# A hybrid pool and S5 encoder step on one core: matmuls moved in the mixers' stage and in the gate and w_out stage, last stores on two queues

## The chip, the cores and the metric

One Trainium2 chip (trn2), one of its eight cores. The metric is the device time of one execution in microseconds (us); lower is better. The kernel is written by hand for the five engines of the core: TensorE (PE), VectorE (DVE), ScalarE (ACT), GpSimd (POOL) and SyncE (SP), which here only issues DMAs.

## The reference, cut to what matters

The program runs one layer of an encoder over a prompt of 2048 frames (one stream) and over 16 new frames of each of 8 running streams, model width 1024, all in f32. The part that the change touches is the first third of the layer and one product over the memory tokens:

```
h = rmsnorm(x); z = h @ w_in                       # 1024 -> 1024
y_pool = pool_mixer(z[..., :512])                  # 4 groups of 128 channels, windows 2, 4, 8, 16
y_ssm  = s5_mixer(z[..., 512:])                    # 32 groups of 16 channels, 64 complex states each
mk, mv = rmsnorm(mem) @ w_k, rmsnorm(mem) @ w_v    # 256 memory tokens -> 1024
x = x + concat([y_pool, y_ssm]) @ w_out            # then cross-attention and the MLP

pool_mixer: pooled = window_mean(u, w) - u;  y = (pooled @ w_pool[g]) * pool_scale
s5_mixer:   y = gelu(S5 scan over the positions of u, plus d_skip * u)
            y = y * sigmoid(y @ w_glu + b_glu)
```

The outputs are the two streams' activations, the new memory keys and values, the last 15 pooling inputs and the last S5 states.

## The kernel before

The program goes stage by stage; between stages all engines meet at a barrier, and tensors go through scratch tensors in HBM (`scr[...]`). Two stages are touched.

**The mixers' stage** (`mixers_memory_and_pools`, L719 on). Positions are cut into 16 steps j inside 128 chunks, so that an S5 group is a product over the 16 steps of a chunk plus a scan over the chunks. TensorE runs five kinds of work in an order written out by hand (L1154 to L1222):

- `injection(q)`, q = 0 to 15, one for each pair of groups: 8 small matmuls into `inj` (L1127). ScalarE copies each out (L911).
- `output(g)`, g = 0 to 31, one for each group: 3 matmuls with `toep` (L1143, L1145) and 4 with `outm`, which use 64 of the rows (L1147). ScalarE takes each out through a GELU (L917). They need `states(Q)` of their quarter (8 groups), a scan on VectorE (L1014 to L1045).
- memory slices n = 0 to 31 (`memory_slices`, L1104): two matmuls of 128x512 each, over a ring of four weight slices that GpSimd loads (L890). Eight slices are a pass (k or v, first or second half of the columns); ScalarE copies the pass out and stores it (`memory_pass`, L929 to L934), and the next pass needs its banks.
- `turn_keys(n)`, n = 0 to 3 (L1116): four transposes of the keys; ScalarE copies and stores them (`keys`, L941), each after the store of the one before has landed.
- `pool_product(s, i)`, s = 0 to 7, i = 0 to 3 (L1161): one matmul of 128x256 or 128x288. s counts halves of the four pooling groups. `windows(s)` on VectorE (L1047 to L1073) makes its input in the one buffer `pooled`, so it can write only when the four products of s-1 are done, and the products of s wait for it. ScalarE scales each out (`scaled`, L952, L953) and stores after the fourth.

On the profile a matmul of f32 shows as two records, so an output is 14 records, an injection 16, a slice 4.

VectorE's order is states 0, windows 0, windows 1, states 1, windows 2, windows 3, states 2, windows 4, states 3, windows 5, 6, 7. SP's queue is in program order too, and a wait in it holds all that is behind: `load_ext(3)` (waits for windows 1), `load_outm(3)`, `load_inj(6)`, the 16 stores of the first quarter's outputs (L827), `load_inj(7)`, and so on. At the end come the stores of the last quarter, and then the six stores of the states and pooling rows (L874 to L878), which wait for ScalarE's last copies (L993 to L998).

The order on TensorE before: injections 0 to 7 with slices 4 to 11; outputs 0 to 7 with slices 12 to 15 and the products of s = 0; injections 8 to 15 with slices 16 to 23 and the products of s = 1 and 2; outputs 8 to 15 with slices 24 to 31 and the products of s = 3 and 4; outputs 16 to 27 with the products of s = 5 to 7; outputs 28 to 31 alone.

**The gate and w_out stage** (`gate_and_output_projection`, L1224 on). It runs over 17 tiles t of 128 rows, `multiply(t)` (48 products in three parts, L81 to L83, into `acc`), and `turn(t - 1)` transposes the normed tile before (L1502). Every second tile needs one more block i of gated values: `gate_products(i)` does four groups m of 12 matmuls of 128x272 into `glu`, which has two banks; group m = 2 needs the bank that ScalarE's sigmoid of group m = 0 has read (L1353), and VectorE multiplies (L1417). The products of blocks 0 to 2 stand ahead of the loop, those of blocks 3 to 7 behind `turn(t - 1)` of t = 1, 3, 5, 7, 9:

```
for t in range(1, TILES):
    multiply(t)
    turn(t - 1)
    if t % 2 and t // 2 + 3 < NB:
        gate_products(t // 2 + 3)
```

ScalarE's order in tile t is: source halves of t + 2 (which wait for `multiply(t)`), the square of t, the copy of the transposed tile t - 1, and then the gates (`gates`) or, on even tiles, the high half of the next block (`block_half`).

## Time and profile before

| what | value |
|---|---|
| median of 3 runs | 3010.23 us (3007.88 to 3012.19) |
| the profiled execution's own time | 3009.01 us |
| its span, first to last instruction | 3007.2 us |
| PE busy in it | 2799.4 us, 93% of the span |
| DVE, ACT, POOL busy | 1317.9, 803.0, 88.2 us |
| mean granted clock of TensorE | 0.953 |

The profile is of one execution. A granted clock of 1.00 means that TensorE runs at 2.4 GHz, and 0.50 at 1.2 GHz; numbers between are means over a stretch. "Idle before" is the time in which an engine did nothing before an instruction, with what released it. Busy time of PE is from pipelined records, so a busy PE may still be slow. The mixers' stage lies at about 257 to 507 us of the span, the gate and w_out stage at about 507 to 801 us.

### The profile page before, as it was taken

To read this page: it belongs to the slowest core of one execution; us is meant where nothing else is said; L and a number is where in the kernel's file an instruction comes from. 1 tells how busy PE (TensorE), PEld (TensorE's weight loads), DVE (VectorE), ACT (ScalarE), POOL (GpSimd) and SP (SyncE) were. 2 spreads that over 40 slices of the span, in tenths; PEclk is the share of its full clock that TensorE was granted. 3 is DMA by queue.
4 is the path that set the end of the run, shared out by engine and by line. 5 is a ranking of instruction groups with operands and counts; after the bars stand their busy time and mean duration, and the time that the engine had idled before them with its cause. 6 is when DMAs were issued, how large, how long until landed. Compare 5 with 4: busy or idle time off the path is not lost.

```text
span 3007.2 us, 37608 instructions
## 1 busy us (share of the span) xinstructions
PE 2799.4 (93%) x14679; PEld 2456.5 (82%) x14679; DVE 1317.9 (44%) x2139; ACT 803.0 (27%) x1612; POOL 88.2 (3%) x197
## 2 busy tenths in 40 slices
PE   7998996999799699799699999999999999999997
PEld 7986565878589687688599999999998999999996
DVE  5872371332310364322444444444456544444444
ACT  4221222322321254322322222222224222222221
POOL 0003100000000000000000000000000000000000
PEclk9998975999899799899799999999999999999999
DMA  5346865343532453445611111111125111111101
GB/s 165 120 131 188 245 162 147 112 145 119 197 102 63 187 158 137 161 178 185 238 42 43 42 42 42 44 40 52 32 77 182 57 42 42 56 42 43 55 28 57
DMA packets 227977, 315.48 MB, mean 105 GB/s; under 512 B 72093, under 2 KB 166877, under 8 KB 227548
## 3 DMA queue, kind: packets, MB, share of 16 engines
q1 hardware_dynamic: 204268, 292.23, 29.6%
q0 software_dynamic: 4736, 13.11, 1.4%
q10 hardware_dynamic: 18864, 8.65, 1.0%
q8 instruction: 73, 1.20, 0.2%
q14 instruction: 36, 0.29, 0.0%
HBM read 219.93 MB, written 94.01 MB: 104 GB/s over the span
## 4 chain that ended last, share of the span: by engine, by line
PE 48%; DVE 1%; DMA 1%; POOL 0%; SPq 0%; issue 0%; ACT 0%; POOLq 0%; DVEq 0%; ACTq 0%
PE s_ps_up L83 8%; PE s_ps_up L81 8%; PE s_ps_up L82 8%; PE s_ps_dn L82 8%; PE s_ps_dn L83 8%; PE s_ps_dn L81 8%; DMA s_xs<-scr_h 1%; DVE s_xs L2501 1%; DMA s_up_raw<-in_w_up_dram 0%; DVE s_xs L2487 0%; POOL s_stat L2370 0%; SPq L2335 0%; DMA s_dn_raw<-scr_h 0%; DVE s_up_lo L2459 0%; DVE s_h_lo L2492 0%
## 5 line engine op out<-in xcount | busy, mean ns | idle before, releaser
L81 PE MATMUL s_ps_up<-s_h_hi,s_up_hi 128*128 128x384 f32 (+1 forms) x1536 | 501.8, 327 | 21.8 <-DVE s_h_lo L2537 21.8
L83 PE MATMUL s_ps_up<-s_h_hi,s_up_lo 128*128 128x384 f32 (+1 forms) x1536 | 501.6, 327 | 0.0
L82 PE MATMUL s_ps_up<-s_h_lo,s_up_hi 128*128 128x384 f32 (+1 forms) x1536 | 501.3, 326 | 0.0
L2487 DVE TENSOR_TENSOR s_xs<-s_xs,s_ps_dn 128x1024 f32<-128x1024 f32 x272 | 331.7, 1221 | 322.9 <-PE s_ps_dn L83 322.9
L81 PE MATMUL s_ps_dn<-s_dn_hi,s_a_hi 128*128 128x512 f32 x1088 | 425.4, 391 | 7.9 <-DVE s_xs L2487 7.9
L83 PE MATMUL s_ps_dn<-s_dn_hi,s_a_lo 128*128 128x512 f32 x1088 | 426.5, 392 | 0.0
L82 PE MATMUL s_ps_dn<-s_dn_lo,s_a_hi 128*128 128x512 f32 x1088 | 426.5, 392 | 0.0
L2397 ACT ACTIVATE s_r<-s_ps_up 128x384 f32<-128x384 f32 (+1 forms) x192 | 90.7, 474 | 1085.9 <-PE s_ps_up L83 1085.9
L81 PEld LDWEIGHTS s_ps_up<-s_h_hi,s_up_hi 128*128 128x128 f32 x1536 | 290.1, 189 | 25.9 <-issue 22.2
L2472 DVE SCALAR_TENSOR_TENSOR s_r<-s_ps_up,s_r 128x384 f32<-128x384 f32 (+1 forms) x192 | 102.2, 534 | 439.9 <-ACT s_r L2397 439.8
L82 PEld LDWEIGHTS s_ps_up<-s_h_lo,s_up_hi 128*128 128x128 f32 x1536 | 290.1, 189 | 3.7
L83 PEld LDWEIGHTS s_ps_up<-s_h_hi,s_up_lo 128*128 128x128 f32 x1536 | 289.9, 189 | 0.0
L81 PEld LDWEIGHTS s_ps_dn<-s_dn_hi,s_a_hi 128*128 128x128 f32 x1088 | 205.3, 189 | 50.0 <-DVE s_xs L2487 9.5
L83 PEld LDWEIGHTS s_ps_dn<-s_dn_hi,s_a_lo 128*128 128x128 f32 x1088 | 205.1, 188 | 43.2
L82 PEld LDWEIGHTS s_ps_dn<-s_dn_lo,s_a_hi 128*128 128x128 f32 x1088 | 205.2, 189 | 40.7
L81 PE MATMUL s_ps_acc<-s_w_hi,s_s_hi 128*128 128x512 f32 x544 | 217.3, 399 | 13.7 <-DVE s_w_lo L1678 13.7
L83 PE MATMUL s_ps_acc<-s_w_hi,s_s_lo 128*128 128x512 f32 x544 | 214.7, 395 | 0.0
L82 PE MATMUL s_ps_acc<-s_w_lo,s_s_hi 128*128 128x512 f32 x544 | 214.6, 394 | 0.0
L81 PEld LDWEIGHTS s_ps_acc<-s_w_hi,s_s_hi 128*128 128x128 f32 x544 | 103.1, 190 | 36.3 <-issue 12.2
L81 PE MATMUL s_ps_acc<-s_h,s_w_hi 128*128 128x384 f32 (+1 forms) x320 | 115.0, 359 | 17.0 <-DVE s_w_lo L1823 17.0
L83 PEld LDWEIGHTS s_ps_acc<-s_w_hi,s_s_lo 128*128 128x128 f32 x544 | 102.8, 189 | 23.4
L82 PEld LDWEIGHTS s_ps_acc<-s_w_lo,s_s_hi 128*128 128x128 f32 x544 | 103.2, 190 | 21.9
(333 smaller groups left out, 3997.3 us busy)
## 6 DMA issues: line engine op xcount, KB each, us to landing
s_up_raw<-in_w_up_dram SPq DMA_DIRECT2D x32, 1024.0 KB, 5.5
s_dn_raw<-in_w_down_dram SPq DMA_DIRECT2D x32, 1024.0 KB, 4.9
scr_x<-s_x SPq DMA_DIRECT2D x34, 512.0 KB, 2.6
scr_h<-s_ht SPq DMA_DIRECT2D x34, 512.0 KB, 3.0
s_x<-in_x_prompt_dram SPq DMA_DIRECT2D x32, 512.0 KB, 4.3
s_t_in<-scr_h SPq DMA_DIRECT2D x17, 512.0 KB, 4.6
s_s<-scr_o SPq DMA_DIRECT2D x17, 512.0 KB, 4.5
s_x<-scr_x SPq DMA_DIRECT2D x17, 512.0 KB, 5.2
```

What stands on the lines that cost most here:

```text
L81: nc.tensor.matmul(out, w_hi, x_hi, start=first, stop=False)
L82: nc.tensor.matmul(out, w_hi, x_lo, start=False, stop=False)
L83: return nc.tensor.matmul(out, w_lo, x_hi, start=False, stop=last)
L2397: nc.scalar.activation(r[:, f, 0:at.wide], up_ps[:, 2 * at.side + f, 0:at.wide], ACT.Relu).then_inc(relu_ok, 1)
L2472: nc.vector.scalar_tensor_tensor(rf, up_ps[:, 2 * at.side + f, 0:at.wide], 0.0, rf, ALU.max, ALU.mult).then_inc(sq_ok, 1)
L2487: nc.vector.tensor_tensor(xs[:, t], xs[:, t], dn_ps[:, bank].rearrange("p a n -> p (a n)"), ALU.add).then_inc(sum_ok, 1)
L2501: nc.vector.scalar_tensor_tensor(xs[:, t], xs[:, t], stat[:, 2, t:t + 1], g_last[:], ALU.mult, ALU.mult).then_inc(y_ok, 1)
```

## The change

**In the mixers' stage** the order on TensorE is another one, and ScalarE's follows it. Slices stand behind every second injection only (slices 4 to 7 with injections 1, 3, 5, 7; slices 12 to 15 with injections 9, 11, 13, 15), behind every second of the outputs 0 to 7 (8 to 11), and behind two of three outputs from 8 on (16 to 31, the last behind output 30). The products of s = 0 stay with outputs 4 to 7; those of s = 1 stand with injections 12 to 15; those of s = 2 to 7 behind outputs 8 to 31, one each, and ahead of that output's slice. The transposes of the keys stand behind outputs 0, 1, 8 and 9. Half of the last quarter's 16 stores goes from SP's queue to ScalarE's, ahead of ScalarE's last copies. VectorE's order and SP's order of loads are unchanged.

**In the gate and w_out stage** the products of blocks 3 to 7 stand inside `multiply(t)`, between k = 3 and k = 4, for the same odd t. The ring of block values `v` has four places in place of three, block 3 is loaded ahead of the loop (ahead of half the loads of w_out), and the high and low half of block i are made a tile earlier.

No instruction is added or taken away on any engine but waits; the numbers of matmuls, activations and DMAs are the same.

```diff
@@ -777,9 +777,22 @@
+        def slice_with_injection(q):
+            return 4 + q // 2 if q < 8 and q % 2 else 8 + q // 2 if q % 2 else None
+        def slice_with_output(g):
+            return 8 + g // 2 if g < 8 and g % 2 else 16 + (g - 8) // 3 * 2 + (g - 8) % 3 if g >= 8 and (g - 8) % 3 < 2 else None
+        def pooled_with_output(g):
+            return (0, g - 4) if 4 <= g < 8 else (g // 4, g % 4) if g >= 8 else None
@@ -823,7 +836,7 @@
                 def store_outputs(Q):
-                    for j in range(STEP):
+                    for j in range(STEP if Q < 3 else STEP // 2):
...
@@ -957,38 +971,28 @@  (ScalarE)
-                injections(0, 4)
+                injections(0, 8)
                 memory_pass(0)
-                keys(0)
-                keys(1)
-                injections(4, 8)
                 act.wait_ge(scale_in, 16)
...
+                for g in range(GROUPS):
+                    if g == QG:
+                        for q in range(8, 16):
+                            injections(q, q + 1)
+                            if q >= 12:
+                                scaled(1, q - 12)
+                        memory_pass(1)
                     outputs(g, g + 1)
...
+                    if g in (0, 1, 8, 9):
+                        keys(g if g < 2 else g - 6)
+                    if (at := pooled_with_output(g)) is not None:
+                        scaled(*at)
+                    if slice_with_output(g) in (23, 31):
+                        memory_pass(slice_with_output(g) // KD)
+                act.dma_start(scr["c"][STEP, :, 0:4].rearrange("p m n -> p (m n)"), pst_own[:].rearrange("p m j b -> p (m j b)")).then_inc(pool_st, 16)
+                for j in range(STEP // 2, STEP):
+                    act.wait_ge(out_ok, GROUPS)
+                    act.dma_start(scr["y"].rearrange("m (g h) j c -> m h g j c", h=SG)[3][:, :, j],
+                                  u[SG * (j % 8):SG * (j % 8) + SG, j // 8, 3 * QG:4 * QG]).then_inc(late_st, 16)
                 act.wait_ge(tail_tr, 1)
@@ -1172,43 +1176,25 @@  (TensorE)
...
+                injections(0, 8)
+                for g in range(GROUPS):
+                    if g == QG:
+                        injections(8, 16)
                     output(g)
...
+                    if g in (0, 1, 8, 9):
+                        turn_keys(g if g < 2 else g - 6)
+                    if (at := pooled_with_output(g)) is not None:
+                        pool_product(*at)
+                    if (n := slice_with_output(g)) is not None:
+                        memory_slices(n, n + 1)
@@ -1233,7 +1219,7 @@
-        VR = 3
+        VR = 4
@@ -1308,6 +1294,7 @@  (SP)
                 load_block(2)
+                load_block(3)
                 for k in range(4, KD):
@@ -1394,14 +1381,17 @@  (ScalarE; VectorE's the same with gated(...))
                 gates(2)
+                block_half(3)
                 for t in range(TILES):
+                    if t % 2 and t // 2 + 3 < NB:
+                        gates(t // 2 + 3)
                     if t + 2 < TILES:
                         source_halves(t + 2)
                     square(t)
                     if t:
                         take_normed(t - 1)
-                    if t // 2 + 3 < NB:
-                        block_half(t // 2 + 3) if t % 2 == 0 else gates(t // 2 + 3)
+                    if t % 2 and t // 2 + 4 < NB:
+                        block_half(t // 2 + 4)
@@ -1486,6 +1479,8 @@  (TensorE)
                     for k in range(KD):
+                        if k == 4 and t % 2 and t // 2 + 3 < NB:
+                            gate_products(t // 2 + 3)
...
                 for t in range(1, TILES):
                     multiply(t)
                     turn(t - 1)
-                    if t % 2 and t // 2 + 3 < NB:
-                        gate_products(t // 2 + 3)
```

How the rows stand on TensorE around output 21, before. Rows with `s_ps_out` are outputs, with `s_ps_pool` a pool product, with `s_ps_kv` a memory slice:

```order
L1161 MATMUL s_ps_pool<-s_pooled,s_wp 128x288
L1143 MATMUL s_ps_out<-s_u,s_toep 128x136
L1147 MATMUL s_ps_out<-s_ha,s_outm 128x136 x2
L1143 MATMUL s_ps_out<-s_u,s_toep 128x136
L1145 MATMUL s_ps_out<-s_u,s_toep 128x136
L1147 MATMUL s_ps_out<-s_ha,s_outm 128x136 x2
L1161 MATMUL s_ps_pool<-s_pooled,s_wp 128x288
```

And in the change, from the product behind output 20, the first of s = 5, on:

```order
L1165 MATMUL s_ps_pool<-s_pooled,s_wp 128x288
L1108 MATMUL s_ps_kv<-s_wring,memT 128x512 x2
L1147 MATMUL s_ps_out<-s_u,s_toep 128x136
L1151 MATMUL s_ps_out<-s_ha,s_outm 128x136 x2
L1147 MATMUL s_ps_out<-s_u,s_toep 128x136
L1149 MATMUL s_ps_out<-s_u,s_toep 128x136
L1151 MATMUL s_ps_out<-s_ha,s_outm 128x136 x2
L1165 MATMUL s_ps_pool<-s_pooled,s_wp 128x288
```

Slice 24, which stood behind output 8 before, now stands behind the product of output 20.

TensorE in the w_out stage, around `turn(0)`, before. `s_ps_acc` is `multiply(1)`, `s_ps_glu` the first gate products of block 3:

```order
L83 MATMUL s_ps_acc<-s_w_hi,s_s_lo 128x512
L1502 MATMUL s_ps_tr<-s_ident,s_xn 128x128 x8
L81 MATMUL s_ps_glu<-s_g_hi,s_glu_hi 128x272
L82 MATMUL s_ps_glu<-s_g_lo,s_glu_hi 128x272
L83 MATMUL s_ps_glu<-s_g_hi,s_glu_lo 128x272
```

And in the change, where the same products begin inside `multiply(1)`:

```order
L83 MATMUL s_ps_acc<-s_w_hi,s_s_lo 128x512
L81 MATMUL s_ps_glu<-s_g_hi,s_glu_hi 128x272
L82 MATMUL s_ps_glu<-s_g_lo,s_glu_hi 128x272
L83 MATMUL s_ps_glu<-s_g_hi,s_glu_lo 128x272
```

The gate products now have the second half of `multiply(1)` behind them, and the transposes come after that.

ScalarE at the end of the mixers' stage in the change, from the memory pass's stores on:

```order
L946 DMA out_new_mem_v_dram<-s_kv 128x2x512
L948 DMA scr_v<-s_kv 256x1x512
L931 ACTIVATE s_u<-s_ps_out 128x2x136
L966 ACTIVATE s_pst_own<-s_ps_pool,s_scale 128x32
L967 ACTIVATE s_pst<-s_ps_pool,s_scale 128x256
L970 DMA scr_c<-s_pst 128x16x64
L991 DMA scr_c<-s_pst_own 128x512
L994 DMA scr_y<-s_u 16x8x136 x8
L997 ACTIVATE s_hist<-s_ps_kv 120x512
```

Before, only L991 and the last GELUs stood ahead of the row on `s_hist`; the memory pass and the last scaled products were over by then.

## Rows read from the trace of the kernel before

**Rows 1.** The page: the granted clock in 40 slices of the span.

```profile
PEclk9998975999899799899799999999999999999999
```

**Rows 2.** Windows: us, PE, PEld, DVE, ACT, POOL busy, PEclk, DMA share, GB/s.

```profile
309.00:337.00 28.00, 28.00 (x139) 19.48 (x139) 0.00 (x0) 5.88 (x12) 2.35 (x5) 1.00 0.70 194
375.00:415.00 40.00, 39.43 (x177) 26.25 (x175) 38.05 (x87) 10.21 (x25) 2.73 (x5) 1.00 0.56 151
416.00:495.00 79.00, 78.87 (x245) 60.44 (x246) 18.54 (x16) 13.83 (x37) 0.00 (x0) 0.50 0.51 114
```

**Rows 3.** Timeline of PE around output 10: start, us, line, tiles.

```profile
386.93 1.98 PE L1104 MATMUL s_ps_kv<-s_wring,memT 128*128 128x512 f32 x4
388.75 0.65 PE L1161 MATMUL s_ps_pool<-s_pooled,s_wp 128*128 128x288 f32 x2
389.24 0.40 PE L1143 MATMUL s_ps_out<-s_u,s_toep 128*128 128x136 f32 x2
...
391.54 0.70 PE L1104 MATMUL s_ps_kv<-s_wring,memT 128*128 128x512 f32 x1
```

**Rows 4.** Timeline of PE behind output 16, the first product of s = 5.

```profile
416.13 1.32 PE L1161 MATMUL s_ps_pool<-s_pooled,s_wp 128*128 128x288 f32 x2 [1.70 <-DVE s_pooled L1072]
417.25 0.66 PE L1143 MATMUL s_ps_out<-s_u,s_toep 128*128 128x136 f32 x2
...
421.45 0.85 PE L1161 MATMUL s_ps_pool<-s_pooled,s_wp 128*128 128x288 f32 x1
```

**Rows 5.** Timeline of PE and windows where slice 22 ran.

```profile
367.92 3.71 PE L1104 MATMUL s_ps_kv<-s_wring,memT 128*128 128x512 f32 x4
371.47 0.60 PE L1161 MATMUL s_ps_pool<-s_pooled,s_wp 128*128 128x256 f32 x2
...
368.00:371.00 3.00, 3.00 (x4) 1.44 (x5) 0.00 (x0) 0.40 (x1) 0.00 (x0) 0.50 1.20 258
371.00:375.00 4.00, 4.00 (x24) 2.06 (x23) 0.00 (x0) 0.87 (x2) 0.55 (x1) 0.95 1.09 238
```

**Rows 6.** Timeline of PE: injections 6 and 7, output 0; key transposes by form.

```profile
302.99 1.20 PE L1127 MATMUL s_ps_inj<-s_u,s_injT 128*64 128x136 f32 x16
...
308.98 0.39 PE L1143 MATMUL s_ps_out<-s_u,s_toep 128*128 128x136 f32 x2
...
L1116 PE MATMUL s_ps_misc<-s_ident,s_kv 128*128 128x128 f32 x16 | 3.0, 320 | 1.2 <-ACT s_kv L929 1.2
```

**Rows 7.** Timeline of SP's queue and of PE around injection 14.

```profile
347.09 11.44 SPq L827 DMA_DIRECT2D scr_y<-s_u  x16
358.57 0.46 SPq L797 DMA_DIRECT2D s_injT<-scr_injT  x1
...
365.88 2.11 PE L1127 MATMUL s_ps_inj<-s_u,s_injT 128*64 128x136 f32 x16 [1.99 <-issue]
```

**Rows 8.** Timeline of DVE: windows 3 after its products of s = 2, end of windows 5.

```profile
375.64 1.36 DVE L1069 TENSOR_TENSOR s_pooled<-s_sums 128x1152 f32<-128x1152 f32 x1 [17.08 <-PE s_ps_pool L1161]
...
414.72 1.36 DVE L1072 SCALAR_TENSOR_TENSOR s_pooled<-s_pooled,s_ext 128x1152 f32<-128x1152 f32 x1
```

**Rows 9.** End of the mixers' stage: ACT's queue, PE, and SP's queue.

```profile
414.35 1.72 ACTq L932 DMA_DIRECT2D out_new_mem_v_dram<-s_kv  x1
...
491.42 1.27 PE L1147 MATMUL s_ps_out<-s_ha,s_outm 64*128 64x136 f32 x4
...
500.65 0.44 SPq L874 DMA_DIRECT2D out_new_ssm_re_s_dram<-s_last  x1
...
507.32 0.42 SPq L1303 DMA_DIRECT2D s_x<-in_w_glu_dram  x1
```

**Rows 10.** Gate and w_out stage: PE's waits, its timeline, and windows of PE alone.

```profile
PE s_ps_glu L81 <- ACT s_gate L1353: 14.0, 7, 2.7
...
571.50 0.39 PE L81 MATMUL s_ps_glu<-s_g_hi,s_glu_hi 128*128 128x272 f32 x1 [1.95 <-ACT s_gate L1353]
...
573.00:576.00 3.00, 3.00 (x15) 0.50 0.95 306
```

More of the change, by code:

```diff
@@ L1461, in _ @@
                 gated(2)
+                block_half(3)
                 for t in range(TILES):
+                    if t % 2 and t // 2 + 3 < NB:
+                        gated(t // 2 + 3)
                     if t + 2 < TILES:
```

77 lines of the change are left out of this document (12 added, 65 removed).

## Prediction

> **What bounds the kernel now.** I read the clock line of the page first [rows 1]: a digit is 75 us, and in the seventh (451 to 526 us) it is 5. The windows [rows 2] say what that is. From 375 to 415 us PE is busy 39.43 of 40 us at clock 1.00; from 416 to 495 us it is busy 78.87 of 79 us at 0.50, which is 1.2 in place of 2.4 GHz. TensorE bounds the mixers' stage in both, but from output 16 on every cycle costs double. The timeline of PE then gives prices at either level. At full clock [rows 3] a slice takes 388.75 - 386.93 = 1.82 us, a pool product 0.49, an output 391.54 - 389.24 = 2.30. At half clock [rows 4, 5] a product takes 417.25 - 416.13 = 1.12, an output 421.45 - 417.25 = 4.20, a slice 371.47 - 367.92 = 3.55. The clock fell when PE had waited 1.70 us for windows 5 [rows 4], and no slice was left to run. It rose at about 371 us, when PE had run a slice through: 0.50 up to 371, 0.95 from there [rows 5]. In the w_out stage PE is bound by its own work except for waits on the sigmoid: 14.0 us in 7 waits [rows 10], five of them behind the tiles in the loop, 1.95 us in the one shown.
>
> **The change, up to output 8.** VectorE and the loads set this part. Injection 6 ran at 302.99 and output 0 at 308.98 [rows 6], with slices 10 and 11 between them; now there is one slice, 1.8 us less. Injection 6 waits for its load, which SP's queue paces as before and which by the DMA view landed at 301.9; PE came to it 1 us later, for it had slices 7 to 9 to run. So output 0 comes 2.8 us earlier. The keys' transposes move behind outputs 0 and 1 and cost 3.0 us / 4 = 0.75 each at most [rows 6], 1.2 together. The last product of s = 0 stood behind slice 15, now it stands ahead of slice 11: 1.8 us. So it is done 2.8 - 1.2 + 1.8 = 3.4 us earlier. It frees windows 1, windows 1 frees load_ext(3), and behind that in SP's queue stand load_inj(6), the 16 stores (11.44 us) and load_inj(7) at 358.57; injection 14 waited for this load until 365.88 [rows 7]. All of it moves by 3.4 us, to 362.5. Behind injection 14 ran 9.5 us up to output 8 (375.4), with two slices, now with one: about 7.4 us, for the clock is low after the wait. **Output 8 starts at 369.9, 5.5 us earlier, but with 8 slices and 4 products more still to run than before.** PE waits longer for loads 2, 6 and 7 in this stretch, since slices that covered these waits have gone; that is in the times above.
>
> **Output 8 to the end of output 31.** Up to the last product of s = 2 (behind output 11) PE runs 4 outputs, 4 products, 2 slices and two sets of transposes: 9.2 + 1.9 + 3.7 + 1.2 = 16.0 us, and I add 0.9 for the second keys' copy, which holds ScalarE until the first one's store has landed: 386.8. From there VectorE rules: rest of windows 3, states 2, windows 4, states 3, windows 5. In the trace this chain runs from 375.64 to 416.08 without a wait worth naming [rows 8], and with the next product at 416.13 it is 40.5 us. So the first product of s = 5, now behind output 20, starts at 427.3. PE has 9 outputs, 8 products and 6 slices for that time: 20.7 + 3.9 + 10.9 = 35.5 us. It stands still for 5.0 us, most of it before that product, with slice 24 ready but behind it in the queue. The clock falls there. From there to the end of output 31: 11 outputs, 11 products, 8 slices = 25.3 + 5.4 + 14.6 = 45.3 us. The first product, slice 24 and a bit more run at half clock: 1.12 + 3.55 in place of 0.49 + 1.82, which adds 2.4. Windows 6 and 7 (fronts of 6 to 7 us and some 3 us behind the products) find 4.1 us of output and slice before each first product and don't stop PE. Output 31 ends at 427.3 + 45.3 + 2.4 = **475.0**. Before it ended at 491.42 + 1.2 = 492.6 [rows 9]. Gain **17.6 us**. In short: 16 outputs and 12 products no longer cost double, and about half of that is given back to waits.
>
> **The end of that stage.** Before, from the end of output 31 to the next stage's first load 507.32 - 492.6 = 14.7 us [rows 9]; SP issued 16 stores up to 500.65, 0.5 us each. Now SP issues 8, 4 us less. But ScalarE has the fourth memory pass with its stores (one took 1.72 us to issue [rows 9]), the last scaled product with two stores, and the 8 stores ahead of its last copies, on which SP's six last stores wait: about 1.1 + 0.4 + 0.7 + 0.8 + 8 x 0.4 + 1.8 + 3.7 + 3.0 = 14.7 us again. I take **0**, between 4 us gained and 3 us lost. The Trainium skill (Trainium Kernel Development and Optimization, Key Constraints) says that issuing DMAs from several engines "only saves the sequencer's issue time"; by that alone the split would give back 8 issues, some 4 us, and the sum would be that much lower. No row here shows ScalarE issuing such stores.
>
> **The w_out stage.** The five waits cost 5 x 1.95 = 9.8 us [rows 10]. Now they stand where ScalarE would only wait for the end of `multiply(t)`: ahead of them it has the source halves, the square and one copy of the tile before, and PE the transposes and four of eight k, which is longer. So the sigmoid of group 0 runs beside the 12 matmuls of group 1, and the wait goes. After the first and the last of the five waits the clock was low for 3.4 us each (573 to 576 at 0.50 [rows 10]), which is 2 x 1.7 = 3.4 us of work. Gain 9.8 + 3.4 = **13.2 us**; 9.8 if the clock dips elsewhere. Block 3's load ahead of w_out's second half moves 0.5 MB, at the 150 to 250 GB/s of [rows 2] and [rows 5] 2 to 3 us of queue; ScalarE took the last of these weights some 3 us after it could have. I take 0, at most 2 us lost. The tile's halves made earlier lie beside `multiply(0)`.
>
> **Sum**: 17.6 + 0 + 13.2 = 30.8 us from the profiled execution's 3009.0, which is 1.2 below the median: **2978 us**. Later stages run the same instructions.
>
> **The rivals.** (1) *The clock swings from output 8 on.* The clock held 1.00 for 28 us with one slice to two outputs and products behind half of them [rows 2], so two slices to three outputs should hold it; what speaks for the rival is that PE now runs small groups over two banks with more waits. Price: PE has 24 outputs, 24 products, 16 slices, 97 us at full clock. In equal spells of both levels they take 97 / 0.75 = 129 us, 32 more, less the 2.4 counted: 3008. The Trainium skill (TensorE: Matmul & The Clock Gate, A second HAM failure mode: psum-queue depth-cycling) has this very pattern: groups that cycle through PSUM banks idle so briefly and often that the clock goes up and down. Before, the outputs cycled two banks as well, and the trace doesn't agree there. Chance 0.06: 0.04 within 0.2%, 0.02 faster.
>
> (2) *The other side: the clock falls before the product of s = 5 and stays low.* The new wait there is longer than the 1.70 us that brought it down before. At half clock the rest costs 11 x 4.20 + 11 x 1.12 + 8 x 3.55 = 86.9 us, not 47.7: 39 more, 3017. Against it: slice 22 brought the clock back in the same stage. It decides once the low stretch lasts 74 us longer than I have it (31 + 6 us, at half the work per time); low from output 16 on would do it at once. Chance 0.07: 0.02 within 0.2%, 0.05 slower.
>
> (3) *The gates stall inside the tile*: ScalarE comes late to group 0, and each odd tile keeps its wait and its dip. 2978 + 13 = 2991. Chance 0.07, faster.
>
> (4) *Forecast*: 0.80, faster.
>
> A measurement of this kernel can tell some 0.2% (6 us) from no change. So faster 0.80 + 0.02 + 0.07 = 0.89, same 0.04 + 0.02 = 0.06, slower 0.05. The forecast's own bounds: 4 us from the stores and 2.4 from a clock that doesn't fall, and some 2 us of loads that land earlier, give 2970; waits for the keys' stores or the loads of up to 10 us and lost 5 us in prologue and handover give 2993. With rival 3 behind that the range ends at 2995.
>
> **What would show it.** Output 8 at about 370 us; PEclk 1.00 over most of 370 to 475 with a low piece of 5 to 10 us near 425; a PE wait of 4 to 5 us on `s_pooled` before the first product of s = 5; the next stage's first load near 490 in place of 507; no `s_gate` waits in the loop and no dip near 570 and 700. Wrong if the clock is low over more than 20 us after output 16, if output 31 ends after 485, or if the w_out stage isn't 10 us shorter.

## The result, and the profile after

The changed kernel takes **2965.57 us**, the median of 4 runs (2963.98 to 2968.49). The kernel before, beside it, takes 3011.21 (3007.88 to 3013.73). The ratio is 0.985, 95% interval 0.9833 to 0.9867: some 45 us faster, where I forecast 32. The time lies below the low end of my range, 2970.

The profiled execution took 2964.3 us with a span of 2962.5, so 44.7 us less span than before. Its page shows the granted clock (a digit is now 74 us) and PE's busy time:

```profile
PE 2755.1 (93%) x14679; PEld 2426.8 (82%) x14679; DVE 1319.3 (45%) x2139; ACT 804.1 (27%) x1612; POOL 88.2 (3%) x197
...
PEclk9998997999899799899899999999999999999999
```

PE runs the same 14679 matmuls with 44 us less busy time (2799.4 before): the time went where the clock was low. The digit 5 of [rows 1] is gone. The windows show what remains of it:

```profile
375.00:412.00 37.00, 34.89 (x165) 24.02 (x163) 35.77 (x85) 9.16 (x23) 3.28 (x6) 1.00 0.85 210
412.00:419.00 7.00, 4.00 (x6) 2.16 (x7) 6.78 (x6) 0.65 (x2) 0.00 (x0) 0.54 1.06 261
419.00:462.00 43.00, 43.00 (x200) 29.38 (x200) 14.57 (x13) 10.86 (x28) 2.19 (x4) 1.00 0.47 118
```

Where [rows 2] had 79 us at 0.50, there are now 7 us at a mean of 0.54. What stands ahead of them is in PE's timeline, at the first product of s = 5; slice 24 behind it runs at half clock (3.49 us), the output behind that at full:

```profile
415.00 1.33 PE L1165 MATMUL s_ps_pool<-s_pooled,s_wp 128*128 128x288 f32 x2 [4.38 <-DVE s_pooled L1076]
416.12 3.49 PE L1108 MATMUL s_ps_kv<-s_wring,memT 128*128 128x512 f32 x4
419.45 0.40 PE L1147 MATMUL s_ps_out<-s_u,s_toep 128*128 128x136 f32 x2
```

PE's waits, summed over the mixers' and the w_out stage (columns: us in total, times, longest):

```profile
PE s_ps_glu L81 <- DVE s_g_lo L1401: 27.4, 1, 27.4
...
PE s_ps_inj L1131 <- issue: 12.8, 2, 7.1
...
PE s_ps_pool L1165 <- DVE s_pooled L1076: 5.1, 2, 4.4
...
PE s_ps_glu L81 <- ACT s_gate L1340: 3.1, 2, 2.7
```

Of the 7 waits on the sigmoid [rows 10] two are left, both ahead of the loop. The two waits on "issue" are for the loads of injections 4 and 12. The first line is the handover.

The places in time, as in the prediction; each comes from a timeline of PE or of SP's queue:

| place | before | forecast | after |
|---|---|---|---|
| output 0 starts | 308.98 | 306.2 | 302.62 |
| injection 14 starts | 365.88 | 362.5 | 353.10 |
| output 8 starts | 375.4 | 369.9 | 358.34 |
| first product of s = 5 | 416.13 | 427.3 | 415.00 |
| output 31 ends | 492.6 | 475.0 | 462.45 |
| next stage's first load | 507.32 | 489.7 | 480.57 |
| first load of the stage behind w_out | 801.20 | 770.4 | 761.57 |
| end of the span | 3007.2 | 2976.4 | 2962.5 |

PE's timeline shows the stretch that differs most from the forecast: injection 12 behind its wait, injection 14 with none ([rows 7] had 1.99 us there), and output 8.

```profile
345.00 2.11 PE L1131 MATMUL s_ps_inj<-s_u,s_injT 128*64 128x136 f32 x16 [5.65 <-issue]
...
353.10 1.20 PE L1131 MATMUL s_ps_inj<-s_u,s_injT 128*64 128x136 f32 x16
...
358.34 0.40 PE L1147 MATMUL s_ps_out<-s_u,s_toep 128*128 128x136 f32 x2
```

SP's queue ahead of injection 14, which answers to the first two of [rows 7]:

```profile
339.26 8.95 SPq L840 DMA_DIRECT2D scr_y<-s_u  x16
348.25 0.43 SPq L810 DMA_DIRECT2D s_injT<-scr_injT  x1
```

So of 44.7 us the mixers' stage gave 30.2, the handover (from the end of output 31 to the next stage's first load) took 3.4 back (18.1 in place of 14.7), the w_out stage gave 12.9, and the later stages 5.1.

### The profile page after: what moved, and what is told of

It is laid out like the page before. It is cut to its first block, busy times and chain, and to the rows that moved or that the text cites. A ratio compares the mean times of both kernels' runs of the same rounds, so it can differ in the third digit from the quotient of the medians.

```text
span 2962.5 us, 37607 instructions
## 1 busy us (share of the span) xinstructions
PE 2755.1 (93%) x14679; PEld 2426.8 (82%) x14679; DVE 1319.3 (45%) x2139; ACT 804.1 (27%) x1612; POOL 88.2 (3%) x197
## 4 chain that ended last, share of the span: by engine, by line
PE 49%; DVE 1%; DMA 1%; POOL 0%; issue 0%; SPq 0%; ACT 0%; POOLq 0%; DVEq 0%; ACTq 0%
PE s_ps_up L83 8%; PE s_ps_up L81 8%; PE s_ps_up L82 8%; PE s_ps_dn L82 8%; PE s_ps_dn L83 8%; PE s_ps_dn L81 8%; DMA s_xs<-scr_h 1%; DVE s_xs L2494 1%; DMA s_up_raw<-in_w_up_dram 0%; DVE s_xs L2480 0%; POOL s_stat L2363 0%; SPq L2328 0%; DMA s_dn_raw<-scr_h 0%; DVE s_up_lo L2452 0%; DVE s_h_lo L2485 0%
## 5 line engine op out<-in xcount | busy, mean ns | idle before, releaser
L81 PE MATMUL s_ps_acc<-s_w_hi,s_s_hi 128*128 128x512 f32 x544 | 218.0, 401 | 14.3 <-DVE s_w_lo L1671 14.3
L81 PEld LDWEIGHTS s_ps_acc<-s_w_hi,s_s_hi 128*128 128x128 f32 x544 | 103.1, 190 | 37.5 <-issue 12.1
```

The costliest lines, as they stand in the source:

```text
L81: nc.tensor.matmul(out, w_hi, x_hi, start=first, stop=False)
```

## The experiments

A run's first load of the mixers' stage lies between 258.7 and 262.4 us of its span, so places in different runs compare to some 2 us, and the stage itself is not the same each time: from this load to the next stage's first load the kernel before took 246.2 us, and the same mixers' code 243.0 us in the run with only the w_out stage changed. Waits and differences within a run compare to tenths. Each run has its own runs of the kernel before beside it, and their medians lie between 3007.1 and 3011.2 us, so runs of different sets are compared by their ratios and traces rather than by their times. Where only one run is told of, the time carries little and the trace is the result.

### Halves of the change

**The new mixers' stage with the old w_out stage.** Edit: the function of the w_out stage is the one of before.

> The new order of the mixers' stage and the split stores, with the gate and w_out stage as before. If the terms add up, this is 31.5 us faster than before less what the later stages gave by chance (5 us): 2978 to 2984. If the two halves depend on each other (the clock's state handed on, loads of the next stage), it is more than 6 us off that. In its profile the five sigmoid waits of 1.95 us are back.

2984.66 us (2982.12 to 2987.09), ratio 0.9917 (0.9893 to 0.9941): 25 us, against 30.2 - 3.4 = 26.8 us in the trace of the change.

**The old mixers' stage with the new w_out stage.** Edit: the reverse.

> The mixers' stage as before, gate products inside odd tiles, a ring of four blocks. If the w_out term was sized right: 12.9 us less, 2998 (2994 to 3001), from its first load to the next stage's first load 281 us in place of 294. Rival: the 5.1 us that the stages after w_out gained in the change come from w_out's side (what it hands on), then 2993 here and the later stages 5 us shorter.

2991.16 us (2986.31 to 2993.07), ratio 0.9931 (0.9905 to 0.9956): 19 us, not 13. The halves add up to 44, which is what independent halves would give, as far as intervals of 14 to 16 us each can tell. The rival falls, for the stages behind w_out took 2207.4 us here, no less than before. The w_out half is worth more than the profile of before let me see, and the traces say why. From its first load (504.21) to the next stage's (783.82) the stage took 279.6 us, and in the eight traces of this study with the new w_out code it took 279.2 to 281.1. With the old code it took 293.9 in the execution that I had, but 297.1 to 299.4 in the eight others. The waits are about the same there (12.9 us in 7 in the run above, [rows 10] has 14.0 in 7), the clock is not: it fell behind two of the five waits in the execution I had, and behind three to five in the others, 3.4 us each time. Five dips in place of two are 3 x 1.7 = 5.1 us more.

### What brings the clock down

**The kernel before, with the products of s = 5, 6 and 7 two outputs later.** No slice moves, so none stands behind output 15.

```diff
+        LATE = {18 + 5 * k + i: (5 + k, i) for k in range(3) for i in range(4)}
-                    if g < 28:
-                        pool_product(5 + g // 4 - 4, g % 4)
+                    if g in LATE:
+                        pool_product(*LATE[g])
```

> The kernel before with one edit: the products of s = 5, 6 and 7 stand behind outputs 18 to 21, 23 to 26 and 28 to 31, so that TensorE never waits for them. No slice is moved; outputs 16 to 31 have none. Theory 1 (the half clock was brought by the one wait of 1.70 us, and outputs without slices keep whichever level they find): PEclk 1.00 through outputs 16 to 31, which end at about 457 in place of 492.6, and the kernel takes some 2975. Theory 2 (the slices among the outputs are what keeps the clock up): the clock falls a few us after the last slice at 412, wait or no wait, outputs end at 490 or later, time within 5 us of before.

3001.44 us (2997.1 to 3010.03, 10 runs), ratio 0.9976 (0.9961 to 0.999): neither number. The trace shows two halves, first PE's only long wait from 375 to 480 us, then the windows ahead of it and behind it:

```profile
PE s_ps_out L1144 <- DMA s_outm<-scr_outm: 6.6, 1, 6.6
```

```profile
415.00:432.00 17.00, 16.95 (x94) 13.09 (x94) 8.65 (x7) 5.21 (x15) 0.00 (x0) 1.00 1.08 237
439.00:479.00 40.00, 40.00 (x125) 30.59 (x124) 7.95 (x5) 6.15 (x16) 0.00 (x0) 0.50 0.18 45
```

Without the 1.70 us wait of [rows 4], outputs 16 to 23 ran at 1.00 with no slice among them. But now PE was so early at output 24 that its outm had not landed: in SP's queue this load stands behind one that waits for windows 5 and behind 16 stores. A new wait took the old one's place, and the clock fell behind that one.

**The same, with the load for outm 6 ahead of the one that waits.**

```diff
-                load_ext(7)
                 load_outm(6)
+                load_ext(7)
```

> The kernel before with the pool products of s = 5, 6 and 7 two outputs later, as in the run before on this question, and the load of outm 6 ahead of the one that waits for windows 5: there PE had held 1.00 without a slice from 415 to 433 us and then waited 6.6 us for outm 6, and the clock was low from there to the end of the stage. Theory 1 (only a wait of 1.7 us or more brings the clock down; it holds without slices): no wait above 1 us between 375 us and the end of output 31, PEclk 1.00 throughout, output 31 ends at 453 to 456 us (492.6 before), the stage's next load is issued near 471, and the kernel takes 2970 to 2978 us. Theory 2 (outputs and products without slices lose the clock sooner or later): it falls somewhere in outputs 20 to 31 without a wait ahead of it, and the time is 2985 us or more.

2996.06 us (2985.85 to 3002.25), ratio 0.9953 (0.9934 to 0.9971). The load still came behind the stores of outputs 8 to 15 (12.5 us of SP's queue), PE waited 2.83 us, and the clock fell again. The question was not answered.

**The same, with all loads of the stage's end ahead of those stores.**

```diff
-                store_outputs(1)
                 load_toep(3)
-                load_outm(6)
                 load_ext(7)
+                load_outm(6)
                 load_outm(7)
+                store_outputs(1)
```

> The kernel before with the products of s = 5, 6 and 7 two outputs later and every load of the stage's end ahead of the stores of outputs 8 to 15, so that no output waits for outm. In the two runs before on this question a new wait (6.6, then 2.8 us) came before output 24, and the clock fell right behind it. Theory 1 (the clock holds without slices as long as no wait is longer than about 1 us): PEclk 1.00 from 375 us to the end of output 31, which ends at 453 to 457 us, and 2968 to 2980 us for the kernel, whose stores end a little later. Theory 2 (outputs and products alone lose the clock sooner or later): it falls in outputs 20 to 31 without such a wait ahead, and the time is 2985 us or more.

2973.22 us, median of five; four lie at 2970.33 to 2977.54 and one at 2995.18; ratio 0.9902 (0.9872 to 0.9932), which the one at 2995 pulls up. The windows of its profiled execution:

```profile
375.00:415.00 40.00, 39.78 (x179) 26.58 (x179) 37.77 (x86) 9.79 (x26) 2.19 (x4) 1.00 0.61 164
415.00:435.00 20.00, 19.52 (x109) 15.04 (x109) 12.49 (x12) 5.67 (x16) 0.00 (x0) 1.00 1.16 251
435.00:460.00 25.00, 21.57 (x124) 16.93 (x124) 5.99 (x4) 7.34 (x20) 0.00 (x0) 1.00 0.69 142
```

The whole waiting of PE from 375 to 455 us:

```profile
PE s_ps_out L1144 <- DMA s_outm<-scr_outm: 0.5, 1, 0.5
PE s_ps_out L1144 <- ACT s_u L918: 0.2, 1, 0.2
```

Theory 1 holds: outputs 16 to 31 run at 1.00 with no slice among them, and output 31 ends at 454.5 us, 38 us earlier than in the kernel before and 8 earlier than in the change. **The slices were not what kept the clock up; the one wait was what lost it.** What the slices do is bring it back: behind the waits of 6.6 and 2.8 us it stayed low for 44 to 48 us, up to the end of the stage, behind the 4.38 us of the change, with slices there, for 6.8, and so it was behind 2.52 us in the next run. That is a comparison of kernels that differ in more than the slices, so it is the likely reading and not a shown one. The run at 2995 would fit an outm that came later than in this execution, where PE waited 0.5 us for it already; it has no trace, so that stays a guess.

**The change, with the products of s = 5 behind outputs 21 to 23.**

```diff
-            return (0, g - 4) if 4 <= g < 8 else (g // 4, g % 4) if g >= 8 else None
+            if g in (20, 24):
+                return None
+            return (0, g - 4) if 4 <= g < 8 else (5, g - 21) if 21 <= g < 24 else (g // 4, g % 4) if g >= 8 else None
+
+        BEHIND_SLICE = {23: (5, 3), 24: (6, 0)}
...
+                    if g in BEHIND_SLICE:
+                        pool_product(*BEHIND_SLICE[g])
```

> The change with the products of s = 5 behind outputs 21 to 23 (two of them at 23, around its slice) and the first of s = 6 behind slice 27. Theory 1 (the wait of 4.38 us before the first product is what brings the clock down for 6.8 us): the wait is under 1 us, PEclk is 1.00 from output 8 to output 31, and output 31 ends at 455.5 to 458.5 us in place of 462.5: 4.1 us from the wait and 2.4 from the clock, less up to 1 us of new waits. Theory 2 (the clock falls also without that wait, since two slices to three outputs are too thin): a low stretch behind output 16 stays, and output 31 ends at 458.5 us or later.

2973.44 us, one run, no gain. The wait of 4.38 us is gone, but the same outm is late again: PE waits 2.52 us before output 24, and the clock is low for 6.8 us behind that. Up to there the clock holds 1.00 from 353 us on, past the place of the old wait, as theory 1 says. Output 31 ends at 464.0 us. That is late, as theory 2 has it, but not for its reason; the step that failed is that I moved PE past a load and did not look at where it stands in SP's queue.

### What the loads wait for

In the kernel before, the load for injections 6 and 7 landed 8.6 us after its issue, in the change 5.5 us, and that is why output 0 came earlier than I forecast. This is steady: 8.3 to 8.9 us in the five traces with the first stretch as before, 5.5 to 5.8 in the six with that of the change and its order of loads. Three things left its neighbourhood: the keys' copies and stores, the slices (each frees a 256 KB weight load of GpSimd), and the first memory pass's store of 512 KB. So I moved each alone in the kernel before.

**The keys late** (transposes, copies and stores behind outputs 0 and 1, as in the change):

```diff
-                keys(0)
-                keys(1)
                 injections(4, 8)
...
                     outputs(g, g + 1)
+                    if g < 2:
+                        keys(g)
```

> The kernel before with one edit: the transposes of keys 0 and 1 and their copies and stores (two of 256 KB, ScalarE's queue) move behind outputs 0 and 1, as in the change; the slices stay. Theory A (the loads of the first stretch land early in the change because the keys' stores no longer share the DMA engines with them): load_inj(3), issued at about 293, lands by 300 in place of 301.9. Theory B (it is the slices' loads that share them): it lands at 301.5 to 302, and output 0 starts no earlier than 307 but for the 1 to 2 us of transposes and waits that TensorE saves. Time 3005 to 3012 by either.

3010.3 us (2999.41 to 3014.73), ratio 1.0 (0.9984 to 1.0017). The load took 7.5 us: 1.1 less. It landed at 301.7, as SP issued it 0.9 us later. Theory A falls as the whole reason: the keys' stores are a third of the 3.1 us.

**The slices late:**

```diff
                 for q in range(5, 8):
                     injection(q)
-                    memory_slices(4 + q, 5 + q)
                 for g in range(0, QG):
                     output(g)
-                    if g % 2:
-                        memory_slices(12 + g // 2, 13 + g // 2)
+                    if g < 7:
+                        memory_slices(9 + g, 10 + g)
```

> The kernel before, with slices 9, 10 and 11 behind outputs 0 to 2 instead of injections 5 to 7 (12 to 15 follow); the keys' transposes stay ahead of injections 4 and 5. Question: why the load for injections 6 and 7 landed 3.1 us sooner in the change. Theory A (GpSimd's 256 KB weight loads, which each slice sets free, share the transfer with it): it is issued at about 293 us and lands by 299.5, in place of 301.9. Theory B (the keys' copy and store cost it; the run with the keys late showed 7.5 us in place of 8.6, so this can be 1 us at most): it lands at 301 or later. By A output 0 starts at 303 to 304.5 (308.98 in the kernel before); by B at 305 to 306, since two slices less stand ahead of it but injection 6 waits. The time of the whole kernel hardly moves in either: 3003 to 3010 us.

3010.38 us, one run. The load took 8.6 us as before, PE waited 2.40 us for it before injection 6, and output 0 started at 304.87. That output 0 came 4 us earlier is the slices' doing, and not the load's. But the edit does not put theory A (the weight loads) to the test, for it left the weight loads beside this load where they were. GpSimd's last one ahead of it, in the kernel before and in this run:

```profile
290.53 0.55 POOL L890 DMA_DIRECT2D s_wring<-in_w_k_dram  x1 [2.50 <-PE s_ps_kv L1104]
```

```profile
291.36 0.55 POOL L890 DMA_DIRECT2D s_wring<-in_w_k_dram  x1 [2.49 <-PE s_ps_kv L1104]
```

In both the next one follows behind 299 us, and slices 9 to 11 free only later ones. In the change GpSimd stood still for 12.13 us there, from 286.99 to 299.12, and issued none beside the load:

```profile
299.12 0.55 POOL L904 DMA_DIRECT2D s_wring<-in_w_k_dram  x1 [12.13 <-PE s_ps_kv L1108]
```

**The memory pass's store late:**

```diff
                 injections(4, 8)
+                store_pass(0)
```

> The kernel before, with one thing moved: ScalarE issues the store of the first memory pass (512 KB) behind injections 4 to 7 instead of ahead of the keys; the keys' copies and stores and all slices stay. Question: the load for injections 6 and 7 took 8.6 us to land in the kernel before, 7.5 with the keys late, 8.3 with the slices late, and 5.5 in the change. Theory C (the pass's store shares the transfer with it): 6.0 to 7.0 us. Rival D (the three effects only come together, or it is SP's own queue ahead of it): 7.8 us or more. Whole kernel 3000 to 3010 us in both, since injection 6 has slices 7 to 9 ahead of it.

**Both stores late:**

> The kernel before, with the first memory pass's store behind injections 4 to 7 and the keys' two copies and stores behind outputs 0 and 1: no store of ScalarE is in flight when the load for injections 6 and 7 is. Theory C: the load lands 5.2 to 6.0 us after its issue, as in the change (5.5). Rival D (stores are not it): 7 us or more. Output 0 stays within 2 us of 308.98 in both, since PE has its slices ahead of it.

3010.18 and 3011.96 us, one run each. The landing of this one load (512 KB, last column: us from issue to landing), first in the run with the pass's store late, then with both late, then in the change:

```profile
s_injT<-scr_injT SPq DMA_DIRECT2D x1, 512.0 KB, 6.7
```

```profile
s_injT<-scr_injT SPq DMA_DIRECT2D x1, 512.0 KB, 6.1
```

```profile
s_injT<-scr_injT SPq DMA_DIRECT2D x1, 512.0 KB, 5.5
```

So 1.9 us are the pass's store, 1.1 the keys', both together 2.5 of the 3.1. What the last 0.6 are stays open; the weight load that the change no longer has beside this one (in the run with both stores late GpSimd issued it at 290.07) would fit, and no run took it away alone. Both runs land inside what theory C said or 0.1 us outside it. None of the four kernels is faster than the kernel before. With stores late output 0 stays where it was (306.67 to 309.49), since PE still has slices 9 and 10 between the injections and slice 11 behind them; with the slices late it comes at 304.87, but the same slices then stand behind the outputs, and the last product of s = 0 comes at 337.42, no earlier than before (336.38).

**The change with 12 more transfers** of 256 KB, from a weight in HBM to a scratch tensor in HBM that nothing reads, issued by GpSimd behind the loads of slices 6 to 17.

```diff
+                    if 6 <= n < 18:
+                        pool.dma_start(scr["spare"][n - 6], io["w_v"][0].rearrange("(k p) n -> k p n", p=P)[n % KD][:, 0:512]).then_inc(spare_in, 16)
```

> The change, with 12 more transfers of 256 KB each (a piece of w_v copied to a scratch tensor in HBM that nothing reads) issued by GpSimd behind the loads of slices 6 to 17, that is mostly in the two stretches in which injections wait for their loads. If bytes on the DMA engines set when load_inj(3), (6) and (7) land, each lands 3 us or more later, the wait before injection 12 grows from 5.65 us, injection 14 waits too, and output 8 starts after 366 in place of 358.4. If these loads are paced by their own queue and its descriptors, output 8 stays within 2 us of 358.4.

2970.24 us, one run. The load for injections 6 and 7 landed in 5.5 us as in the change, but none of the 12 was issued beside it: SP issued it at 296.13, and GpSimd issued none of them between 288.21 and 303.77. So this says nothing on the 3.1 us. SP issued it 2 us later against its own start, the wait before injection 4 grew from 7.13 to 9.07 us and that before injection 12 from 5.65 to 7.26, and output 8 came at 364.08, 5.7 us later (4.7 against its own start). That lies between what the two readings said (after 366, or within 2 us of 358.4). So more bytes in flight do cost here, by less than I had put it.

### The handover

**All 16 last stores on SP's queue**, as before the change:

```diff
-                    for j in range(STEP if Q < 3 else STEP // 2):
+                    for j in range(STEP):
```

> The change with the last 16 stores of the outputs all on SP's queue, as before. In the change ScalarE's queue took 3.12 + 4.91 us to issue its last stores, and only then made the copies on which SP's six last stores wait; from the end of output 31 to the next stage's first load it took 18.2 us, before 14.7. Theory 1 (the split costs more than it gives, since ScalarE's copies stand behind its stores): 15 us or less here, and 2 to 4 us faster than the change, 2962 to 2964. Theory 2 (DMA engines full of stores set this end, whoever issues them): 18 us again and no difference.

2968.67 us (2966.08 to 2970.47), ratio 0.9873 (0.9848 to 0.9898): no gain. Its handover is 482.02 - 463.98 = 18.0 us, the change's 18.1, which is theory 2's number. SP needs 10.78 us for 16 stores, and in the change 7.29 for its 8, with ScalarE's 8 beside them. In the kernel before it needed 7.46 for the same 16; the first row is the kernel before, the second this run:

```profile
493.15 7.46 SPq L827 DMA_DIRECT2D scr_y<-s_u  x16
```

```profile
464.51 10.78 SPq L840 DMA_DIRECT2D scr_y<-s_u  x16
```

These 3.3 us are the whole of what the handover of this run is longer by than before. The fourth memory pass's stores and those of the last sums now leave just ahead of them; that they are the reason is the likely reading, not tried. Sharing gives SP 3.5 us, and ScalarE's copies take them back: ScalarE starts its six last copies only when its own stores are issued, as its queue in the change shows.

```profile
464.33 3.12 ACTq L991 DMA_DIRECT2D scr_c<-s_pst_own  x1
467.48 4.91 ACTq L994 DMA_DIRECT2D scr_y<-s_u  x8
472.44 0.60 ACT L997 ACTIVATE s_hist<-s_ps_kv 120x512 f32<-120x512 f32 x1 [8.54 <-issue]
```

SP's queue in the same execution stands still from 470.27 to 474.15 for them:

```profile
462.98 7.29 SPq L840 DMA_DIRECT2D scr_y<-s_u  x8
474.15 0.36 SPq L887 DMA_DIRECT2D out_new_ssm_re_s_dram<-s_last  x1
...
480.57 0.42 SPq L1289 DMA_DIRECT2D s_x<-in_w_glu_dram  x1
```

**The copies ahead of ScalarE's stores.** Edit: the store of the own sums and the loop over the eight stores move behind the six copies.

> The change with ScalarE's six last copies ahead of its store of the own sums (3.12 us of issue) and its eight stores of y (4.91 us). Theory 1 (SP's six last stores wait for the copies, and that is what made the handover 18.1 us in place of the 14.7 forecast): from the end of output 31 to the next stage's first load 14 to 15.5 us. Theory 2 (the stores' landing behind the fourth memory pass and the sums rules, whichever engine issues them; the run with all stores on SP had 18.0 us): 17 us or more.

2965.35 us, one run. SP goes on at once, and the handover is 476.64 - 462.1 = 14.5 us:

```profile
462.60 7.30 SPq L840 DMA_DIRECT2D scr_y<-s_u  x8
469.95 0.62 SPq L887 DMA_DIRECT2D out_new_ssm_re_s_dram<-s_last  x1
...
476.64 0.42 SPq L1289 DMA_DIRECT2D s_x<-in_w_glu_dram  x1
```

Theory 1 holds: it is the place of the copies that counts, although the run before had theory 2's number, and 3.6 us come back. The single time does not show it, for the later stages of that execution took 2207.4 us and those of the change 2200.9, with the same code.

### A better version

**The change with loads earlier**: the load of injections 4 and 5 ahead of ext 0, that of 12 and 13 ahead of ext 3, that of 14 and 15 ahead of the 16 stores. The edit moves two more than the expectation names: the load of injections 6 and 7 ahead of ext 1, and outm 6 ahead of ext 7, which waits for windows 5.

```diff
+                load_inj(2)
                 load_ext(0)
-                load_inj(2)
+                load_inj(3)
                 load_ext(1)
-                load_inj(3)
...
-                load_ext(3)
                 load_outm(3)
                 load_inj(6)
+                load_ext(3)
+                load_inj(7)
                 store_outputs(0)
-                load_inj(7)
...
+                load_outm(6)
                 load_ext(7)
-                load_outm(6)
```

> The change with other places for loads in SP's queue: the load for injections 4 and 5 ahead of ext 0, the one for 12 and 13 ahead of ext 3, the one for 14 and 15 ahead of the stores of outputs 0 to 7. Theory 1 (loads rule up to output 8): the wait before injection 4 falls from 7.13 us to under 2, output 0 starts at 297 to 299 (302.62), the wait before injection 12 (5.65 us) falls to under 2, output 8 starts at 348 to 351 (358.4 in the change), and all behind it moves along: 2955 to 2959 us (2965.6). Rival (VectorE rules: states 0 end at 297 and windows 0 stand behind ext 0, which now lands later): output 8 no earlier than 354 us, time 2961 or more.

2958.63 us (2954.24 to 2965.07), ratio 0.9842 (0.9824 to 0.986). Output 0 starts at 297.29 and output 8 at 345.95, 12 us earlier than in the change (its first load 0.9 us earlier), more than I expected; the wait before injection 4 is 2.26 us, and none is left before injection 12. The rival falls. The wait before the first product of s = 5 is 4.38 us as in the change: the chain of windows moved along with output 8. Output 31 ends at 451.5. The profiled execution's span is 10 us shorter than the change's, as the stage says; the medians differ by 7, among runs that lie 11 us apart, and by the ratios, 0.9842 here and 0.985 for the change, the times alone do not tell the two apart.

**All three**: these loads (all five), the products of s = 5 later, the copies first.

> The change with the loads' new places, with the products of s = 5 behind outputs 21 to 23 (the wait of 4.4 us before the first of them filled with output 21), and with ScalarE's last copies ahead of its own stores. Sum of three: 7 to 10 us up to output 8, 4 us before the first product of s = 5 and up to 2.4 us of low clock behind it, 3 to 4 us in the handover: 2965.6 - 14 to 20 = 2946 to 2952 us, PEclk 1.00 from output 8 to output 31. Rival (the chain of windows and states rules whatever PE does: an earlier output 8 only makes the wait before the first product of s = 5 longer, and the stores that leave late slow the next loads): 2957 us or more.

**2952.34 us** (2948.61 to 2956.77), ratio 0.9819 (0.9803 to 0.9835): faster than the kernel before, and by the ratios some 9 us faster than the change (0.985, 0.9833 to 0.9867), whose interval it just touches. That is 0.3 us above the 2946 to 2952 that I had added up; the rival's 2957 or more falls. Its window over the outputs from 8 on:

```profile
345.00:446.00 101.00, 97.36 (x456) 67.03 (x455) 62.24 (x109) 26.68 (x67) 7.10 (x13) 1.00 0.77 187
```

The clock is 1.00 throughout, no wait of PE is over 0.9 us, output 31 ends at 446.2, and the next load is issued at 460.56 (14.3 us behind it). With outm 6 ahead of the load that waits, moving the products gives what it did not give alone. Against the change output 31 is 16 us earlier, 14 against its own start, and the handover 3.8 shorter, so the stage and its handover are 18 us shorter; the medians differ by 13, of which 3 are the difference between the runs of the kernel before beside them (3007.84 and 3011.21). The later stages took 2207.0 us in this execution, 6 more than in the change's.

## Why the prediction was right or wrong

**The mechanism was right in its main part.** The 79 us at half clock are gone, the low piece that is left from output 8 on stands behind the one wait that I had named, and the direction and the rank of the parts came out: mixers, then w_out, nothing from the split stores. One premise does not hold as I put it: I took the slices for what holds the clock at 1.00 among the outputs. With the products later and the loads ahead of the stores it held 1.00 for 40 us with no slice at all; the 1.70 us wait was what lost it. From forecast to trace the 30.8 us became 44.7 by 12.5 more in the mixers' stage, 3.4 less in the handover, 0.3 less in the w_out stage, and 5.1 of the later stages, which are luck.

**Up to output 8: this term was mis-sized, and it is the step that failed.** I wrote that "Injection 6 waits for its load, which SP's queue paces as before", and of the chain up to injection 14 that "All of it moves by 3.4 us, to 362.5". Both hold the loads' transfers fixed and move only their issue. Forecast 5.5 us, measured 17.0 (375.4 to 358.34). The missing 11.5 us, worked out from the two traces (some 2 us of it can be the one execution of the kernel before, where output 8 came 114.3 us behind the first load; in the four other traces with the same code up to there it came 112.0 to 114.2 us behind):
- Output 0 is 6.4 us earlier, not 2.8, and the products behind it follow: the last product of s = 0 starts 7.4 us earlier (336.38, now 328.99), not 3.4. That is 4.0. Had the load landed at 301.9 as I assumed, output 0 would have come 2.1 + 1.8 us behind it, at 305.8. It landed 3.1 us sooner, PE met no wait for it, and 2.5 of those 3.1 come from the stores that the change moved away, as the runs show. What held output 0 in the change was injection 4's own load (a wait of 7.13 us).
- From there to injection 14: 5.4. SP gets through ext 3, outm 3 and the load of injections 12 and 13 in 0.6 us less, the 16 stores take 8.95 in place of 11.44 us [rows 7], and the next load lands 2.8 us sooner (4.4 in place of 7.2); against that injection 14 starts 0.4 us behind this landing, as PE still ran the work behind injection 12's wait. The two groups of traces stand well apart here: 11.3 to 12.1 us for the stores and 6.2 to 8.6 for the load in the nine with the order of before, 8.9 to 9.5 and 4.3 to 4.8 in the six with that of the change. In the kernel before the second memory pass's store and the third keys' store were issued in this stretch (339.13 and 354.01); in the change they come behind it (360.84, 362.94). That it is again these stores is argued from the first case, not tried.
- From injection 14 to output 8: 5.2 us in place of 7.4. The low clock came, but behind the wait for injection 12 (5.65 us), and was over before injection 14. That is 2.2.

**Output 8 to output 31: right, within 1 us.** From VectorE's step on windows 3 behind the products of s = 2 to the first product of s = 5 (415.00) are 40.5 us, as forecast from [rows 8]:

```profile
374.51 1.36 DVE L1073 TENSOR_TENSOR s_pooled<-s_sums 128x1152 f32<-128x1152 f32 x1 [11.13 <-PE s_ps_pool L1165]
```

PE stood still for 4.38 + 0.74 = 5.1 us (forecast 5.0), the clock was low for 6.8 us, and from there to the end 47.5 us passed (forecast 47.7). All of it only starts 12.3 us earlier.

**The handover: 18.1 us, not 14.7, 0.4 beyond the far end of my bounds.** I had added up ScalarE's queue at 0.4 us for each of the eight stores and at most 0.8 for the sums' store; they took 0.61 and 3.12. And I had SP issue its 8 in 4 us less; they took 7.29 us, the 16 of before 7.46. The Trainium skill's rule (Trainium Kernel Development and Optimization, Key Constraints), that issuing from several engines only saves the sequencer's issue time, agrees with what the runs show: 3.5 us of SP's time saved, in the run with the copies first the handover is 14.5 in place of the 18.0 with one queue. By the rule alone the sum would have been 4 us lower, and that would have been nearer for a wrong reason: with the copies behind the stores, the handover did not get shorter than with one queue.

**The w_out stage: right in this execution (12.9 us, forecast 13.2), short in the median.** "3.4 low clock" counted the dips of one execution; the others have more of them, which is 3 to 5 us.

**Later stages.** "Later stages run the same instructions" is so, but they are not the same time: 2199.5 to 2208.9 us in all executions seen here, with no order by kernel. The execution of the change lies near the low end. 5.1 of the 44.7 us are that and not the change.

**The rivals.** (1) The clock does not swing: 1.00 from 419 to 462 us. Of the Trainium skill's pattern of groups that cycle through PSUM (TensorE: Matmul & The Clock Gate, A second HAM failure mode: psum-queue depth-cycling) no trace here shows anything at two banks, with slices (43 us) or without (the 40 us from 415 to 455 us of the run with the products later and all loads ahead of the stores). (2) The clock did fall before the product of s = 5, and came back. The runs on this show how near the rival was: the two kernels that met such a wait with no slices left kept the low clock to the end of the stage, as the kernel before did. (3) No gate stalls in the loop.

My low end took "some 2 us of loads that land earlier", and the time came out 4.4 us below it; without the 5.1 us of luck in the later stages of the profiled execution it would have come out near it. The bound for such a term must come from the row: this load took 8.6 us with 0.8 MB of ScalarE's stores beside it.

## What to carry to other kernels

When a change moves a step, its stores move too. Ask of every load on the critical path which transfers were in flight beside it, and take the load's landing as changeable, not only its issue. When a wait disappears, ask which load the engine now meets earlier, and where that load stands in its queue: moving 12 products two places was worth 9 us with a load left late, and some 36 in the median with that load, and two more, ahead of 16 stores. And a stage that runs at the low clock may owe it to one wait far ahead; remove that first, and only then fill.

## What I had not expected of the hardware

- The same code of the later stages takes 2199.5 to 2208.9 us, and the granted clock is low there for 105 to 118 us in all. A single profile is no base for terms below some 5 us, not even for the code that it shows.
- The clock fell behind waits of 1.70, 2.52, 2.83, 4.38 and 6.57 us in this stage, but not behind those of 2.26 and 1.87 us in the version with loads earlier, nor behind one of 2.85 us before injection 6 in the run with only the w_out stage changed, and behind two to five of the five equal waits in the old w_out stage. How long the wait is does not decide alone; what else does is open.
- One store of ScalarE (the own sums) took 3.12 us to issue behind the fourth pass's stores, where [rows 9] has 1.72 for another; 16 stores of y on one queue took 7.46, 8.95, 10.78 and 11.44 us in different company.
